# Regrouping the normalisation of x tiles 4 to 11 around the first v tiles in a fused decoder layer

**Profiler page.** One profiled execution on the slowest core, in us unless ns is written; L12 is line 12 of the kernel. 1 busy time (PEld: TensorE's weight loads), 2 busy tenths in 40 slices (PEclk: granted clock), 3 DMA queues, 4 the chain that ended last, 5 costly groups with the idle time before them and its releaser, 6 DMA issues.

```text
span 462.1 us, 7133 instructions; the slowest of 8 cores (459.3 to 462.2 us)
## 1 busy us (share of the span) xinstructions
PE 402.8 (87%) x2391; PEld 219.2 (47%) x2402; DVE 238.2 (52%) x380; ACT 143.4 (31%) x270; POOL 122.0 (26%) x160
## 2 busy tenths in 40 slices
PE   0311937999999999999999999999999999999992
PEld 0211424555465556555555555555445555544441
DVE  0302054865558899798322332233335738357965
ACT  1401275653323433333322222222112222223421
POOL 5300033233240077600132212242112223121521
PEclk9999977999999999999999999999999999999997
DMA  7999899955379906060006000019910050297344
GB/s 169 192 163 165 173 304 242 197 71 76 58 110 154 133 2 92 0 92 3 0 12 93 1 0 1 1 23 142 221 74 0 0 184 1 46 284 313 143 173 193
DMA packets 27013, 49.68 MB, mean 107 GB/s; under 512 B 1512, under 2 KB 17376, under 8 KB 26961
## 3 DMA queue, kind: packets, MB, share of 16 engines
q0 software_dynamic: 17760, 19.92, 31.0%
q1 hardware_dynamic: 8929, 28.24, 19.6%
q10 hardware_dynamic: 288, 1.05, 0.8%
HBM read 60.32 MB, written 9.27 MB: 151 GB/s over the span
## 4 chain that ended last, share of the span: by engine, by line
PE 76%; DMA 11%; DVE 5%; issue 3%; POOL 3%; ACT 1%; DVEq 0%; POOLq 0%; ACTq 0%; SPq 0%
PE pbk L363 43%; PE pbk L511 12%; DMA w_v<-w_in 10%; PE pbk L475 6%; PE pbk L480 6%; PE pbk L414 4%; DVE st L713 1%; DMA xin<-xp 1%; DVE pt L621 1%; PE pbk L387 1%; DVE xn L663 1%; POOL rr L836 1%; PE pbk L450 1%; PE pbk L487 1%; PE pbk L502 1%
## 5 line engine op out<-in xcount | busy, mean ns | idle before, releaser
L882 POOL TENSOR_TENSOR mergedT<-sma,smb 128x412 bf16<-128x412 bf16 (+1 forms) x40 | 40.7, 1018 | 160.8 <-DVE smb L783 160.8
L780 DVE TENSOR_TENSOR sma<-pbk,sma 128x412 bf16<-128x412 f32 (+1 forms) x40 | 23.5, 588 | 99.7 <-PE pbk L475 99.7
L363 PE MATMUL pbk<-hT,w_ma 128*128 128x412 bf16 (+1 forms) x320 | 62.4, 338 | 0.0
L363 PE MATMUL pbk<-hT,w_mb 128*128 128x412 bf16 (+1 forms) x320 | 62.4, 337 | 0.0
L511 PE MATMUL pbk<-w_out,mergedT 128*128 128x512 bf16 x250 | 54.9, 379 | 0.3
L602 ACT ACTIVATE sma<-pbk 128x412 bf16<-128x412 f32 (+1 forms) x40 | 20.6, 514 | 100.1 <-PE pbk L363 100.1
L363 PEld LDWEIGHTS pbk<-hT,w_ma 128*128 128x128 bf16 x320 | 31.0, 98 | 25.8 <-issue 1.6
L363 PEld LDWEIGHTS pbk<-hT,w_mb 128*128 128x128 bf16 x320 | 31.2, 98 | 24.7
L511 PEld LDWEIGHTS pbk<-w_out,mergedT 128*128 128x128 bf16 x256 | 25.0, 98 | 30.1
L387 PE MATMUL pbk<-ident_b,xn 128*128 128x128 bf16 x128 | 12.1, 251 | 29.8 <-DVE xn L663 29.6
L475 PE MATMUL pbk<-sga,w_bab 128*128 128x412 bf16 (+1 forms) x160 | 34.4, 337 | 0.0
(11 more groups left out here) (128 smaller groups left out, 509.1 us busy)
## 6 DMA issues: line engine op xcount, KB each, us to landing
xhi<-xp SPq DMA_DIRECT2D x8, 512.0 KB, 15.6
w_f<-w_out SPq DMA_DIRECT2D x2, 2048.0 KB, 11.8
xlo<-xp SPq DMA_DIRECT2D x8, 512.0 KB, 12.7
yp<-xhi SPq DMA_DIRECT2D x8, 512.0 KB, 3.2
yp<-xlo SPq DMA_DIRECT2D x8, 512.0 KB, 2.6
xin<-xp SPq DMA_DIRECT2D x6, 512.0 KB, 10.3
w_scale<-w_ada POOLq DMA_DIRECT2D x2, 1024.0 KB, 22.2
w_shift<-w_ada POOLq DMA_DIRECT2D x2, 1024.0 KB, 34.1
```

Source lines behind the costliest of these rows:

```text
L363: ins = e.matmul(bk[:, 0:c1 - c0], w[:, k, j * 128:(j + 1) * 128], hT[:, k, c0:c1], start=k == 0, stop=k == 7)
L780: e.tensor_tensor(sma[n % 3][:, 0:w], bk[:, 0:w], sma[n % 3][:, 0:w], ALU.mult).then_inc(s("t1"), up("t1", (i, p)))
L882: e.tensor_tensor(mergedT[:, i, c0:c1], sma[n][:, 0:c1 - c0], smb[n][:, 0:c1 - c0], ALU.add).then_inc(s("merged"), up("merged", (i, p)))
```

**Starting point.**

| | before |
|---|---|
| time, median of 3 runs | 463.05 us (462.94 to 463.43) |
| the profiled execution's own time | 463.77 us |
| its span, slowest core (core 6) | 462.2 us (all cores 459.3 to 462.2) |
| granted TensorE clock, mean | 0.983 on core 6, 0.984 median of each die |
| TensorE busy | 402.8 us, 87% |
| VectorE, ScalarE, GpSimd busy | 238.2, 143.4, 122.0 us |
| clock in slices of 11.55 us | below 0.9 in slices 6 and 7 alone (57.8 to 80.9 us), 0.7 there |

**Computes.**

```python
h = rmsnorm(x, norm_gain) * (1.0 + scale[:, None]) + shift[:, None]   # scale, shift, gate from silu(c) @ w_ada
z = h @ w_in
a, ga, u, v, gb, ma, mb = jnp.split(z, ...)          # 512, 512, 512, 512, 512, 1024, 1024 columns
ya, new_pool = pool_mixer(a, ...)                    # trailing means over 2, 4, 8, 16 positions, minus the token
ya = ya * jax.nn.silu(ga)
yb, new_v = spatial_gate(u, v, ...)                  # gelu(u) * (W @ layernorm(gelu(v)) + b), chunks of 128
yb = yb * jax.nn.silu(gb)
merged = jax.nn.sigmoid(ma) * (ya @ w_branch_a) + jax.nn.sigmoid(mb) * (yb @ w_branch_b)
x = x + gate[:, None] * (merged @ w_out)
y = rmsnorm(x, final_gain)
```

**Patch.** Only the list of stages changes. Tiles 4 to 7 were handled one by one, each ahead of one of the v tiles 0 to 3. Now tiles 4 and 5 (squares, one root for both, both scalings) stand ahead of v tile 0, and 6 and 7 in the same way ahead of v tile 1. Tiles 8, 9 and 10 had their squares behind v tiles 1, 2 and 3, and tile 11 behind those; now all four squares stand behind v tile 3. T1 and E1 keep their place ahead of v tile 3. The loads of x on SyncE follow the list: 4, 5, 8, 6, 9, 7, 10, 11 before, and 4 to 11 in order now. What each stage does is as it was.

```diff
             order += [("a", 3), ("a", 4), ("const", "rest")]
         for i in range(4):
             t = 4 * b + i
-            if b == 0:
-                order += [("X", t + 4), ("root", t + 4, t + 5), ("xn", t + 4)]
-                order += [("T", 1), ("E", 1)] if i == 3 else []
+            if b == 0 and i < 2:
+                order += [("X", 2 * i + 4), ("X", 2 * i + 5), ("root", 2 * i + 4, 2 * i + 6), ("xn", 2 * i + 4), ("xn", 2 * i + 5)]
+            if (b, i) == (0, 3):
+                order += [("T", 1), ("E", 1)]
             order += [("v", t)]
-            if b < 2 and i > 0:
+            if b == 1 and i > 0:
                 order += [("X", t + 7)]
             if t > 0:
                 order += [("vn", t - 1)]
         if b < 2:
             n = 4 * b + 8
-            order += [("X", n + 3), ("root", n, n + 4)] + [("xn", t) for t in range(n, n + 4)]
+            order += [("X", n + 3)] if b else [("X", n + i) for i in range(4)]
+            order += [("root", n, n + 4)] + [("xn", t) for t in range(n, n + 4)]
             order += [("a", b + 1), ("T", b + 2), ("E", b + 2)]
```

**After the run.** Faster: a run takes 0.56% less time than it did.

| | before | after |
|---|---|---|
| time, median | 463.24 us (462.94 to 464.06, 4 runs) | 461.1 us (460.67 to 499.78, 4 runs) |
| ratio of the undisturbed runs | 1 | 0.9944, 95% interval 0.9924 to 0.9964 |
| the profiled execution's own time | 463.77 us | 460.67 us |
| its span, slowest core | 462.2 us (core 6) | 459.1 us (core 4) |
| spans of all cores | 459.3 to 462.2 us | 455.7 to 459.1 us |

The ratio puts the gain at 2.6 us (463.24 x 0.0056), with 1.7 to 3.5 us as its interval. The 499.78 us is an execution in which one die ran at a lower clock; the ratio leaves it out. Two lines were added above every function that is shown here, so L363 of before is L365 of after, L387 is L389, L414 is L416, and L692 is L694.

The account below looks back on a forecast made before the run. VectorE's queue order was taken to bound TensorE, whose transposes wait one after another for normalised tiles. A gain of 2.6 us, with 0.2 us taken off for the clock, led to 460.7 us, range 459.4 to 462.9.

Parts of the forecast that it names:

- Tile 7 is ready near 66.7, T1 ends near 67.6: Transposes of x tiles 4 to 7: with pairs, normalised tile 7 comes at 66.7 instead of 71.6; they end some 5 us earlier.
- Not all of that reaches the end: the evictions stand behind two v tiles, 2 x 1.8 us: VectorE's evictions after the transposes of tiles 4 to 7: two v tiles' statistics and normalisation, 2 x 1.8 us, now precede them.
- a1 starts near 73.0, 2.6 us gained: Second column piece's "a" projection: evictions start at 70.3 to 70.9, take 2.35 us, so it starts at 73.0 instead of 75.6.
- T2 loses nothing, or some tenths: Transposes of tiles 8 to 11: their moved squares fill 71.0 to 75.3, before the projection ends near 78.8; at most tenths lost.
- 0.2 us off for the clock: TensorE's hole before the projection: 0.2 us taken off the gain for the clock, which was down to 0.50 there.
- the forecast way to a slower kernel: TensorE waits about 2 us before the projection, whose 5.79 us double at clock 0.50: about 465.5 us; chance of slower 0.06.
- The gain carries to the end: After the transposes of tiles 8 to 11: TensorE hardly waits, so the 2.6 us gained reach the end of the kernel.

**Why the prediction was right, and which of its steps were off.**

The kernel became 2.6 us faster (ratio 0.9944, interval 0.9924 to 0.9964), and 2.35 us was forecast (460.7 us from 463.05 us). **The main cause: two normalised tiles now follow each other on VectorE, with no v tile's statistics and root between them, and their data is there in time.** The last of tiles 4 to 7 is ready at 66.0 us instead of 71.6, and the projection that needs them (a1, the second column piece of "a") starts at 72.34 instead of 75.60. With the pairs alone, the squares of tiles 8 to 10 left where they had been, the kernel took 460.3 us against 463.8 (ratio 0.9924); with the new order of loads and without the pairs it took 465.93 us (1.0044). That last kernel kept the moved squares, for which TensorE waited 1.49 us; its transposes of tiles 5, 6 and 7 came 4.3 and 3.9 us apart as in the kernel before. So it is the pairs, with the loads that they need.

- **"Tile 7 is ready near 66.7, T1 ends near 67.6"** (T1 is the transposes of tiles 4 to 7) held: 66.03 and 67.38. In the kernel before, one tile's scaling, a v tile's statistics on VectorE, its root on GpSimd and the next tile's root there formed a loop of 3.9 to 4.3 us for each tile. The change takes two of those loops out. It stands on the loads of tiles 6 and 7 ahead of 8 and 9. With the pairs but the old loads, ScalarE waited 3.27 us for tile 7 on the slowest core, and the kernel took 463.37 us against 463.8 (ratio 0.9992, interval 0.9982 to 1.0002). Neither part does it alone.
- **"Not all of that reaches the end: the evictions stand behind two v tiles, 2 x 1.8 us"** held: from tile 7's scaling (66.03) to the first eviction (69.64) it is 3.61 us. So of the 5.4 us by which T1 ends earlier (72.77 to 67.38), 3.26 arrive at the projection: it waited 1.55 us for the evictions, and the fourth v tile took 0.59 us longer than before (with a faster v tile the wait would have been that much longer, as the evictions set the start). With those evictions put ahead of the third v tile's statistics, the way from the second pair's transposes to the projection was 5.18 us long instead of 6.83, and the kernel took 458.9 us, 1.4 us below the pairs alone. But that 1.4 us is not the price of the queue order by itself: where the projection had the full clock in both kernels, 1.1 us of the earlier start was lost again at the transposes of tiles 8 to 11, which leaves 0.5 us; where it had run slow with the pairs alone, about 2 us were won. The Trainium skill's page "PSUM — Partial Sum Buffer", section "Engine vs sequencer instructions", states that the queues of ScalarE, VectorE and GpSimd are strict FIFO; the trace agrees, as the evictions, free to go at 67.38, wait until 69.64 while VectorE works on older entries.
- **"a1 starts near 73.0, 2.6 us gained"** was 0.7 us too late: it started at 72.34. The terms that were mis-sized are the second pair's root, taken at 65.0 and finished at 64.5 (the squares of tile 4 had begun at 55.66 on this core, against 56.50 on the slowest core of the kernel before), the two scalings, 1.42 us instead of 1.52, and the start of the evictions, taken as 70.3 to 70.9, where the lower end alone followed from the 3.6 us.
- **"T2 loses nothing, or some tenths"** held: 0.3 us (3.26 us gained at the projection ahead of it, 2.97 us behind it). The squares of tiles 8 to 11 fill ScalarE to 75.6 as forecast (75.3). "Loses nothing" is true only against the kernel before, where these transposes (T2) also followed the scalings one by one: with the squares left in their old places they were over 1.2 us sooner on cores at the full clock (7.39 us from the projection to the next v tiles, against 8.6). Without the projection to hide them they would cost: without the pairs, the same four squares end at 79.3 and TensorE waits 1.49 us.
- **"0.2 us off for the clock"** was the wrong size, and its place was missed. On the slowest core the projection ran at the full clock, 5.79 us. The fourth v tile ran at 1.2 GHz for all of its 3.62 us (3.03 before), but the projection waited for the evictions behind it anyway, so on this core the term measured nothing. On the cores 0, 1, 3, 5, 6 and 7 the projection took 7.12 to 7.46 us instead of 5.8, 1.3 to 1.7 us lost behind the new wait of 2.2 to 2.7 us. Those cores were ahead, and the metric is the slowest core, so the time does not show it. It is the forecast way to a slower kernel (the clock low through the projection) in a mild form: less than a third of its 5.8 us, and in the profiled execution not on the core that counts. With the pairs alone it did reach that core (7.45 us). For that way 465.5 us was written; its own terms, 463.05 less 2.6 plus 5.79, give 466.2.
- **The gain carries to the end**: from the projection of the third column piece to the end of the span it is 371.4 us before and 371.3 us after.

On the slowest cores of the two profiled executions the terms add up: 3.26 us gained at the projection, 0.29 lost at T2, nothing for the clock, 2.97 us in all, against 2.6 less 0.2 us in the forecast. The forecast lies 0.25 us from the 2.6 us of the ratio, closer than its terms were to the trace: the start was 0.7 us off, T2 0.3 us the other way, and the clock term stood for a loss that did not come. That closeness is in part luck.

Open: what the move of the squares does to the time of the whole kernel. The traces show a cost of 1.2 us on cores at the full clock and none on the others, but the intervals of the change (0.9924 to 0.9964) and of the pairs alone (0.9909 to 0.9939) overlap, and the two ran on different occasions. Open too is why the clock fell on some cores and not on others.

**What to carry to other kernels.**

When several engines walk through one list of stages, look for the loop that crosses engines and comes round for every tile (here scaling, statistics, root, next root, scaling: about 4 us), and batch what feeds the waiting engine so that the loop comes round fewer times. Then check three things before you count the gain: that the data is there in the new order, which work has moved ahead of the consumer's next step in the same queue (here 3.6 us of statistics ahead of the evictions, for which TensorE waited 1.55 us), and where the freed engine waits next (here at T2, behind scalings that came no earlier). A row that begins without a wait can still be paced by another engine inside it, so measure from one landmark to the next and not by the waits alone. The order of one engine's queue can differ from that of the others: moving one stage on VectorE alone won another 1.4 us, the larger part of it because the clock stayed up.

**What the runs showed of the hardware.**

The clock can fall during a wait of TensorE, and also after the wait has ended, in the middle of dense work. Core 3 of the kernel after, in slices of 1 us (busy times of TensorE, its weight loads, VectorE, ScalarE and GpSimd, then granted clock, DMA share, GB/s):

```profile
67.00:68.00 1.00, 0.28 (x1) 0.00 (x0) 1.00 (x3) 0.57 (x2) 0.21 (x1) 0.93 1.21 248
68.00:69.00 1.00, 0.00 (x0) 0.00 (x0) 1.00 (x4) 1.00 (x4) 0.00 (x0) 1.00 0.84 217
69.00:70.00 1.00, 0.57 (x4) 0.36 (x5) 0.85 (x3) 1.00 (x3) 0.00 (x0) 1.00 0.89 287
70.00:71.00 1.00, 1.00 (x6) 0.49 (x5) 0.66 (x2) 1.00 (x4) 0.64 (x1) 0.77 0.87 324
71.00:72.00 1.00, 1.00 (x4) 0.45 (x3) 0.00 (x0) 1.00 (x4) 0.12 (x1) 0.50 1.08 324
72.00:73.00 1.00, 1.00 (x4) 0.46 (x3) 0.00 (x0) 0.58 (x3) 0.52 (x2) 0.50 0.98 307
```

TensorE stood for 2.15 us until 69.43, with 1.00 granted, worked on at full clock for about a microsecond, and only then the clock fell to 0.50; the projection took 7.46 us. On core 6 it fell at 68.4 us, before the projection started at 68.72, in a wait of 2.58 us. On cores 2 and 4, where the wait was 1.55 us, nothing fell. The two kinds of core differ in more than the wait: on 2 and 4 the transposes and the v tile ahead of it ran at 0.50 to the v tile's end, which is also why their wait was shorter. So the length of the wait is not shown to be the cause. With the evictions moved forward the projection took 5.78 to 6.12 us on all eight cores. The Trainium skill's page "TensorE: Matmul & The Clock Gate", Part 1, states that the gate has two states, 1.2 and 2.4 GHz; the rows agree, as full slices show 0.50 or 1.00 and what lies between stands in slices with a change in them.

The moment at which the same transfers land differs between cores of one execution. In the kernel after, ScalarE had to wait for tile 4 on cores 0, 2, 4, 6 and 7, and began its squares at 52.9 us on core 6 and at 55.9 us on core 0; on core 4 it waited for tile 5 as well, until 57.66. The first transposes of T1 started between 57.4 us (core 6) and 61.0 us (core 4), and the core on which they started last was the slowest.
